# Hybrid pool, attention and conv-FFN step: the order and pace of the first weight loads

### What does this kernel compute?

```python
def layer(x, pool_prefix, pos0, attend, conv_prefix, g_mix, w_in, ...):
    h = rmsnorm(x, g_mix)
    z = h @ w_in
    u, q, k, v, gl = jnp.split(z, SPLITS, axis=-1)
    a = pool_mix(u, pool_prefix, pos0, w_pool_grp, pool_scale)
    o, k_state, v_state = attend(q, k, v, sinks)
    ga, gb = jnp.split(jax.nn.sigmoid(gl), N_BRANCHES, axis=-1)
    mixed = ga * (a @ w_branch_pool) + gb * (o @ w_branch_attn)
    x = x + mixed @ w_out
    f, conv_state = conv_ffn(x, conv_prefix, g_ffn, w_up, conv_w, conv_b, w_down)
    return x + f, ...          # then rmsnorm(x, g_final)
```

### What was edited?

An issue of pair 1 to 10 now waits for an earlier landing: pairs 1 and 2 for quarters 2 and 3 of pair 0, pair i from 3 on for pair i-2. The vectors are split: the first 28 columns (the norms' gains and the pool scale) stay first on ScalarE's queue, and the rest goes to SyncE's queue behind pair 3. The small loads move: ident from behind pair 2 to behind pair 1, table to behind pair 3, the caches to behind pair 4, pool_state from pair 4 to 6, pool_w from 4 to 8, conv_state from 11 to 12. There are 12 warm-up matmuls in place of 8.

```diff
-WARM = 8
+WARM = 12
...
                 if i >= RING:
 
                     sp.wait_ge(units_done, 2 * (i - RING) + 2)
+                elif i > 2:
+
+                    sp.wait_ge(w_in[i - 2], 16)
+                else:
+                    sp.wait_ge(w_first[i + 1], 16)
                 sp.dma_start(ring[:, i % RING, :, :], weights[i].rearrange("p (t c) -> p t c", c=P))\
                     .then_inc(w_in[i % RING], 16)
 
-                if i == 2:
+                if i == 1:
                     sp.dma_start(ident[:, :], tables[:, T_IDENT:T_MASK]).then_inc(ident_in, 16)
+                elif i == 3:
                     sp.dma_start(table[:, T_MASK:N_TABLE], tables[:, T_MASK:N_TABLE]).then_inc(table_in, 16)
+                    sp.dma_start(vec[:, V_CONV:N_VEC], vectors[:, V_CONV:N_VEC]).then_inc(vec_in, 16)
+                elif i == 4:
                     sp.dma_start(ckT[:, :], cache_k).then_inc(cache_in, 16)
                     sp.dma_start(cv[:, :], cache_v).then_inc(cache_in, 16)
-                elif i == 4:
+                elif i == 6:
                     sp.dma_start(pstate[:, :, :], pool_state).then_inc(pool_in, 16)
+                elif i == 8:
                     sp.dma_start(wgrp[:, :, :], pool_w).then_inc(pool_in, 16)
-                elif i == RING:
+                elif i == 12:
                     sp.dma_start(cstate[:, :, :, :], conv_state).then_inc(conv_in, 16)
...
-            a.dma_start(vec[:, :], vectors).then_inc(vec_in, 16)
+            a.dma_start(vec[:, 0:V_CONV], vectors[:, 0:V_CONV]).then_inc(gain_in, 16)
...
-            dve.wait_ge(vec_in, 16)
+            dve.wait_ge(gain_in, 16)
             for k in range(KD):
...
             dve.wait_ge(table_in, 16)
+            dve.wait_ge(vec_in, 16)
```

More of the change, by code:

```diff
@@ L196, in hybrid_layer @@
         w_in = [sem(f"w_in{n}") for n in range(RING)]
-        vec_in, ident_in, table_in = sem("vec_in"), sem("ident_in"), sem("table_in")
+        vec_in, gain_in, ident_in, table_in = sem("vec_in"), sem("gain_in"), sem("ident_in"), sem("table_in")
         cache_in, pool_in, conv_in = sem("cache_in"), sem("pool_in"), sem("conv_in")
```

### What did one profiled run look like?

The page is one execution under the profiler, slowest core; times in us unless marked ns, Lnnn a source line. Parts: engine busy times, 40 slices in busy tenths (PEclk is TensorE's granted clock), DMA queues, the critical chain, the costliest instruction groups (busy, mean ns, idle before and its releaser), DMA issues.

```text
span 241.2 us, 4374 instructions; the slowest of 8 cores (237.4 to 241.2 us)
## 1 busy us (share of the span) xinstructions
PE 226.1 (94%) x1818; PEld 219.5 (91%) x1818; DVE 87.7 (36%) x276; ACT 56.2 (23%) x136; POOL 31.9 (13%) x74
## 2 busy tenths in 40 slices
PE   6957899999999999999999999999999999999980
PEld 5636889999979999999999999999999999999970
DVE  1434228915220342112455464554645530000004
ACT  3251002810001000223543242432424331000110
POOL 0004030682000000441000000000000112111202
PEclk9999999999999999999999999999999999999997
DMA  6999999999999999999999999888888950000002
GB/s 146 216 313 326 311 297 286 284 316 325 350 334 325 345 327 340 337 336 333 327 330 334 303 299 319 274 293 261 278 306 245 300 190 0 3 0 3 0 0 94
DMA packets 10675, 60.34 MB, mean 250 GB/s; under 512 B 1504, under 2 KB 2416, under 8 KB 3872
## 3 DMA queue, kind: packets, MB, share of 16 engines
q1 hardware_dynamic: 10224, 59.12, 77.1%
q0 software_dynamic: 288, 0.84, 0.9%
q10 hardware_dynamic: 144, 0.11, 0.2%
HBM read 58.66 MB, written 1.40 MB: 249 GB/s over the span
## 4 chain that ended last, share of the span: by engine, by line
PE 80%; DMA 6%; SPq 6%; ACT 3%; DVE 3%; issue 1%; DVEq 1%
PE PS L324 59%; PE PS L479 17%; DMA ring<-weights 6%; ACT prob L517 2%; SPq L271 2%; SPq L276 1%; SPq L266 1%; SPq L265 1%; PE PS L375 1%; PE PS L429 1%; PE PS L402 1%; SPq L275 1%; ACT L523 1%; DVEq L125 1%; DVE big L644 0%
## 5 line engine op out<-in xcount | busy, mean ns | idle before, releaser
L324 PE MATMUL PS<-h2g,ring 128*128 128x138 f32 x704 | 83.4, 280 | 0.0
L324 PEld LDWEIGHTS PS<-h2g,ring 128*128 128x128 f32 x704 | 83.2, 189 | 0.0
L479 PE MATMUL PS<-act,ring 128*128 128x138 f32 x352 | 41.7, 280 | 0.0
L479 PEld LDWEIGHTS PS<-act,ring 128*128 128x128 f32 x352 | 41.6, 190 | 0.0
L540 ACT ACTIVATE conv<-ext,vec 128x138 f32<-128x138 f32 x44 | 19.8, 497 | 52.1 <-DVE ext L722 52.1
L324 PEld LDWEIGHTS PS<-hn,ring 128*128 128x128 f32 x256 | 30.6, 189 | 1.3 <-issue 0.8
L324 PE MATMUL PS<-hn,ring 128*128 128x138 f32 x256 | 31.6, 282 | 0.1
L734 DVE SCALAR_TENSOR_TENSOR conv<-ext,vec,conv 128x138 f32<-128x138 f32 x88 | 27.8, 358 | 0.8
L324 PE MATMUL PS<-xg,ring 128*128 128x138 f32 (+1 forms) x128 | 17.0, 289 | 2.5 <-DMA ring<-weights 2.5
L324 PEld LDWEIGHTS PS<-xg,ring 128*128 128x128 f32 x128 | 16.1, 189 | 3.4 <-DMA ring<-weights 2.2
L721 DVE TENSOR_TENSOR ext<-PS,inv 128x138 f32<-128x138 f32 x22 | 6.6, 302 | 33.0 <-PE PS L324 33.0
(11 more groups left out here) (135 smaller groups left out, 169.3 us busy)
## 6 DMA issues: line engine op xcount, KB each, us to landing
ring<-weights SPq DMA_DIRECT2D x53, 1024.0 KB, 17.3
xT<-x SPq DMA_DIRECT2D x4, 266.0 KB, 6.5
ring<-weights SPq DMA_DIRECT2D x4, 256.0 KB, 7.7
y<-yg SPq DMA_DIRECT2D x2, 207.0 KB, 2.2
u<-uext POOLq DMA_DIRECT2D x1, 336.0 KB, 9.0
table<-tables SPq DMA_DIRECT2D x1, 297.0 KB, 14.4
wgrp<-pool_w SPq DMA_DIRECT2D x1, 256.0 KB, 17.9
y<-yg SPq DMA_DIRECT2D x1, 138.0 KB, 1.8
```

The costliest lines, as they stand in the source:

```text
L324: ins = pe.matmul(out, w, row(n), start=n == 0, stop=n == count - 1)
L479: ins = pe.matmul(acc(f"down{m}")[:, 0:OWN], w, act[:, k, :], start=k == 0, stop=k == NFF - 1)
```

### How long did it take before?

| | |
|---|---|
| time, median of 3 runs | 241.62 us (241.15 to 244.16) |
| the profiled execution: own time, span | 242.81 us, 241.2 us |
| spans of the 8 cores | 237.4 to 241.2 us |
| TensorE busy | 226.1 us (94%) |
| VectorE, ScalarE, GpSimd busy | 87.7, 56.2, 31.9 us |
| DMA | 60.34 MB, mean 250 GB/s |
| chain that ended last | PE 80%, DMA 6%, SPq 6%, ACT 3%, DVE 3% |

### Did it help?

The kernel now needs 1.9% more time.

The changed kernel takes 1.0193 times the time of the kernel before, 95% interval 1.0148 to 1.0238: slower by about 4.7 us of 241.55. Its profiled execution took 246.38 us, and one more took 246.61. The other two had two cores at a granted clock near 0.88 and took 266.7 us, as some executions of the kernel before do too, which is why its plain median is 256.63 us; the ratio leaves them out.

The account below looks back on a forecast made before the run. TensorE was taken to bound the kernel; u 6.6 us earlier, less 1 us for late loads, gave 5.6 us on core 5. As other cores gain less, 241.62 - 5.4 = 236.2 us was forecast, range 232.8 to 239.8 us.

Parts of the forecast that it names:

- TensorE bounds the kernel, and the end moves by what its early work moves: From pair 3's start at 30.11 us TensorE hardly idles until its last matmul, so the end moves by what that start moves.
- I take off 1 us for late caches, or for pool_w, which lands near 40 us and holds GpSimd's pooling: Deduction of 1 us from the gain, for late caches or for pool_w landing near 40 us and holding GpSimd's pooling.
- 3.3 us a pair after pair 3 at 21: Loads of weight pairs: at 316 GB/s each megabyte takes 3.3 us, bringing pairs 1, 2, 3 near 14, 17 and 21.
- u starts near 23.5 us: 6.6 us earlier: TensorE, after q, the transposes and q's fourth unit: u starts near 23.5 us, 6.6 us earlier.
- x did not come by 11 us: Start of the kernel: 2.1 MB (x and pair 0) land near 11 us; the last quarter had landed at 14.5 us.
- k and v did not end near 15 us: TensorE's early projections: k and v end near 15 us instead of 19.5, following the earlier x.
- the following megabytes: Loads behind x and pair 0: 3.3 us each at 316 GB/s, pairs 1, 2, 3 near 14, 17 and 21 us.
- full all the while, at 228 to 316 GB/s: DMA engines early in the kernel before: full at 228 to 316 GB/s, so the change moves bytes in order of need.
- 5.6 us on core 5: Summed gain on core 5: 5.6 us; other cores, up to 3.8 us faster already, gain less.
- The strongest way to the other side: Two pairs in flight leave DMA engines partly idle, late tables and pool_w hold attention and pooling: 243.5 us.
- The chance of 0.03: Chance given to slower; within 2% had 0.42, and faster by over 2% (below 236.8 us) had 0.55.
- near 6.7 us: TensorE's warm-up: four more matmuls take 1.9 us and end near 6.7 us, while x is still arriving.

### Why was the prediction wrong?

The prediction gave 236.2 us, faster by 2.2%; measured was slower by 1.9%. The main cause of the measured outcome: pool_w, the 256 KB of group weights for the pooling mixer, moved in SyncE's queue from behind weight pair 4 to behind pair 8, lands at 50.0 us instead of 35.4 on the slowest core, and GpSimd's pooling waits for it although only TensorE reads it. TensorE idles 1.79 to 3.34 us for the pooling, and on four of the eight cores it then runs at half clock for a while. With pool_w alone put back the kernel took 1.0001 of the time before (0.9976 to 1.0026), and with it left late but the pooling not waiting for it 0.9996: the whole 1.9% is that wait.

- **TensorE bounds the kernel, and the end moves by what its early work moves: right.** From attention's last matmuls to the down matmuls it is 124.91 us on the slowest core of either kernel; on average the down matmuls start 2.81 us later, and the pieces found before 70 us (0.89 us earlier scores, 2.50 idle, 1.03 lower clock) sum to 2.64.
- **"I take off 1 us for late caches, or for pool_w, which lands near 40 us and holds GpSimd's pooling": the mechanism was right, the term mis-sized.** pool_w is issued right behind pair 8, which waits for the landing of pair 6. By the prediction's own 3.3 us a pair after pair 3 at 21, pair 6 would have landed near 31 us; on the slowest core the issue of pool_w came at 41.5 us, with 8.5 us more to land: 50.0 us for "near 40", and 48.5 on average. The term measured 2.50 us of idle and 1.03 us of lower clock, means over the cores, and 3.30 + 1.73 us on the slowest. The lower clock was not in the sum at all. Pooling takes 9.4 us behind the landing (50.09 to 59.49), and TensorE was free for it at 56.3 us. A landing at 40 us would have ended pooling near 49.4 us and cost nothing, even with TensorE 6.6 us earlier than the 58.92 us of the kernel before; so the 1 us was a guess, and the late landing is the step that failed.
- **"u starts near 23.5 us: 6.6 us earlier" (u is the projection of pairs 3 and 4, and what follows moves with it): this step failed too.** On average attention's scores, one projection after u's start, came 0.9 us earlier, and on the core that is latest there 0.9 us earlier as well (31.43 for 32.36). Three terms were wrong. x did not come by 11 us but by 12.5 on average, 1 us earlier than before. k and v did not end near 15 us but at 17.6 (19.1 before); on the slowest core not x held them, for TensorE started them at 9.12 us, worked without a gap to 18.60, and had a granted clock of 0.62 from 8 to 12 us. And the following megabytes did not come at 316 GB/s, 3.3 us each: pairs 2 and 3 landed near 23.1 and 26.4 us on that core, where 17 and 21 were expected. With two pairs in flight the engines moved 236 GB/s from 12 to 16 us, mean over the cores, where the kernel before moved 347. From 8 to 24 us this is 4 x 0.042 + 4 x 0.111 + 8 x 0.040 = 0.93 MB less, nearly a pair. The prediction had read the engines of the kernel before as full all the while, at 228 to 316 GB/s; between its two rows core 5 shows less:
```profile
8.00:12.00 4.00, 3.94 (x14) 2.83 (x12) 1.97 (x4) 0.65 (x1) 0.00 (x0) 1.00 0.88 179
```
  Also "5.6 us on core 5" read the slowest core of one execution as a fixed property; in the changed kernel's profile core 5 was the fastest (239.2 us).
- **The strongest way to the other side named the cause and sized it too small:** it had idle DMA engines and the late pool_w give back all and 2 us more, 243.5 us against about 246.2 by the ratio. Even its own 243.5 us lay above the stated range of 232.8 to 239.8 us. The chance of 0.03 was for more than 2% slower; the measured 1.9% (1.5 to 2.4) lies at the edge between that and "within 2%", which had 0.42.
- **Pacing is not what made pool_w late, but it made the lateness dearer.** With the pacing waits alone taken out, pool_w is issued 18 us sooner and lands at 48.9 us instead of 50.0 on core 7 (on average 47.4 for 48.5). But pooling then has no slack left, so this 1.1 us is idle time one for one (1.38 us for 2.50 on average), and the lower clock costs 0.47 us for 1.03: the time was 1.0087, about half of the loss. In the kernel before, with pool_w alone moved behind pair 8, it landed at 48.0 us on average and the time was 1.0067. Issued on average at 40.6, 22.1 and 19.3 us in these three kernels, it landed at 48.5, 47.4 and 48.0: the bytes ahead of it in the queue set its landing, hardly its issue. The Trainium skill, in "DMA: Bandwidth & Descriptors", section "Queues, rings and completion order", says that each DMA engine consumes the descriptors of a ring in ring order; the trace agrees, with 25.8 us from issue to landing for 256 KB unpaced and 8.5 us paced.
- **Twelve warm-up matmuls in place of eight end "near 6.7 us": about right** (1.06 + 5.08 = 6.14 us on core 7). They were never set back alone, so what they bring was not measured.

With pooling no longer waiting for pool_w the change brings nothing that can be measured (0.9996). With the pacing then loosened to three pairs the kernel reached 0.9971 (0.9947 to 0.9995), and with no pacing 0.9978 (0.9944 to 1.0011): the order of the loads is worth about half a per cent at most, not the 2.2% that was forecast.

### What carries over to other kernels?

When small loads are moved back in a queue, list for each its first waiter, not its first reader: a semaphore shared by two loads makes the waiter of the early one wait for the late one. Price the place by the bytes ahead of it, and subtract the work between its landing and its use. Pacing by landings with too few transfers in flight leaves DMA engines idle (a share of 0.69 on the slowest core from 12 to 16 us here); look at that share in the windows before counting on the full rate.

### What did the runs show of the hardware?

A gap of 2 to 3 us in TensorE's work can cost half as much again in clock or more, and not on every core. Of the eight cores of the changed kernel, those with gaps of 2.18, 2.78, 3.30 and 3.34 us had a stretch at a granted clock of 0.50, TensorE's level of 1.2 GHz, and took 9.49 to 10.52 us from the pooling matmuls to attention's last ones; those with gaps of 1.79, 1.92, 2.26 and 2.47 us stayed at 1.00 and took 7.83. Windows of the changed kernel, core 7, around its gap (the third number from the end is the granted clock, a mean over the window):
```profile
56.00:59.50 3.50, 0.29 (x3) 0.05 (x1) 1.50 (x3) 0.00 (x0) 3.00 (x11) 1.00 0.97 332
59.50:61.50 2.00, 1.91 (x11) 1.94 (x12) 0.87 (x3) 0.00 (x0) 0.52 (x1) 0.67 0.93 341
61.50:66.00 4.50, 4.50 (x31) 4.50 (x31) 0.39 (x2) 0.29 (x1) 0.00 (x0) 0.77 1.01 354
66.00:70.00 4.00, 4.00 (x29) 3.05 (x30) 0.40 (x2) 0.57 (x2) 0.00 (x0) 1.00 1.02 315
```
Inside it:
```profile
60.50:63.50 3.00, 3.00 (x15) 3.00 (x14) 1.10 (x4) 0.00 (x0) 0.00 (x0) 0.50 0.95 336
```
Here, and on the cores with 2.18 and 2.78 us, the clock fell after TensorE had resumed. On core 6 (3.34 us, resumed at 57.86) it fell within the gap:
```profile
57.00:57.80 0.80, 0.00 (x0) 0.00 (x0) 0.00 (x0) 0.00 (x0) 0.72 (x4) 0.50 0.87 307
```
On all four it came back while TensorE worked. In the kernel before with pool_w alone moved, core 5 had a gap of 3.08 us and no fall:
```profile
58.74 1.18 PE L415 MATMUL PS<-d,wgrp 128*128 128x138 f32 x8 [3.08 <-issue]
```
```profile
58.70:60.70 2.00, 1.96 (x16) 1.99 (x17) 1.17 (x4) 0.00 (x0) 0.47 (x1) 1.00 0.96 341
```
So the length of the gap alone does not decide it; what does is not shown. The two levels are those that the Trainium skill names in "TensorE: Matmul & The Clock Gate", section "Part 1: The HAM clock gate".
